# One-core hybrid transformer kernel: block sums in four 32-column tiles, an earlier state-space lead, another order in the first RWKV pair, and unused products ahead of waits

### What is the reference?

```python
# block 1, two layers: 0 has the hybrid mixer, 1 a short convolution
mod = silu(c) @ ada_w[i] + ada_b[i]            # six vectors of 1024: shifts, scales, gates
x = x + g1 * mixer(modulate(rms_norm(x), sh1, sc1))
x = x + g2 * swiglu(modulate(rms_norm(x), sh2, sc2))
# hybrid mixer: attention (8 query heads, 512 latent + 256 context keys) beside a state-space scan
dt = softplus(p_dt + dt_bias);  a = -exp(a_log)
xbc = silu(conv3(p_xbc) + conv_b)              # 6 tiles: 4 of x, 1 of B, 1 of C
a_cs = cumsum(dt * a)                          # per chunk of 128 tokens, both directions
y_diag = (C B^T * mask * exp(a_cs_i - a_cs_j)) @ (x * dt)
out = concat(attention, rms_norm(y * silu(z))) @ w_out
# block 2: RWKV7 mixing (16 heads = 8 pairs) and dilated attention, a cross-attention, an FFN
x = rms_norm(x, final_norm)                    # the input of block 2
k = p_k * (1 + (a - 1) * k_a);  kk = normalized(p_k * k_k)
y = rwkv7_scan(r, decay, k, v, -kk, kk * a)    # chunks, solved by products and level masks
u = rms_norm(h) @ ffn_w1;  h = h + square(relu(u)) @ ffn_w2
```

### What does the change do?

It has four parts.

1. **Block sums.** `block_sums` now does four products, one in each tile of 32 columns: the weights are 32 columns of ones, the moving side is a 128 x 256 piece of ACC, and the 1024 sums stand as rows in the four quarters of bank 6. ACT copies them to ACC_ROWS (`rows_copied`, between the two copies of turned weights), and PE turns them with two products of 128 x 4 (`block_columns`, after the second turn of the step). `block_mod` comes after the third unit of the step.
2. **State-space lead.** The small operations of dt go to the start of the attention steps and into steps 14 and 15 (`softplus_parts` stands ahead of the last three units); the SiLUs of tiles 0 to 2 come before the last copy of the attention output, 3 to 5 after it; the sums of dt * a come right behind the last values, in bank 7. The transposes of x wait for s3, those of B for s4, where all of them waited for s5.
3. **Unused products.** `warm(b, n)` does n products of 128 x 512 whose result nobody reads: 6 ahead of the output projection, 6 ahead of each of the three sublayers of block 1, and 7 ahead of the last feed-forward's second product, 31 in all.
4. **First RWKV pair.** cs, t and km stand ahead of nmax, the reciprocal and nk; PE's transposes wait for kt, and rk is waited for at level 4; `rstd` goes to DIL0[:, 7], and POOL scales one tile of X after the masks of each pair.

```diff
@@ -1313,8 +1320,16 @@
                 if b:
                     pe.wait_ge(blocks_dve.sem, blocks_dve.done(f"b{b - 1}"))
                 pe.wait_ge(aw_used[(KD * b + KD - 1) % AW_SLOTS], (KD * b + KD - 1) // AW_SLOTS + 1)
-                for f in range(KD):
-                    mm = nc.tensor.matmul(bank[6][:, 2 * f:2 * f + 2], ACC[:, b % 2, f * P:(f + 1) * P], ONES[:, 0:2], start=True, stop=True)
+                for j in range(4):
+                    mm = nc.tensor.matmul(PS[32 * j:32 * j + 32, 6, 0:2 * P], ONES[:, 0:32], ACC[:, b % 2, 2 * j * P:2 * (j + 1) * P], start=True, stop=True)
+                mm.then_inc(blocks_pe.sem, blocks_pe.step(f"r{b}"))
+
+            def block_columns(b):
+
+                pe.wait_ge(at_act.sem, at_act.done(f"r{b}"))
+                for c in range(2):
+                    dst = bank[6][:, 0:KD].rearrange("p (j c) -> p j c", c=2)[:, :, c]
+                    mm = nc.tensor.matmul(dst, ACC_ROWS[:, c * P:(c + 1) * P], IDENT[:, 0:P:32], start=True, stop=True)
                 mm.then_inc(blocks_pe.sem, blocks_pe.step(f"b{b}"))
...
@@ -1363,21 +1378,35 @@
                 turn(g, 0)
                 fill(g, range(3, 5))
                 turn(g, 1)
+                for b in ended(g):
+                    block_columns(b)
                 fill(g, range(5, KD))
...
-            pe.wait_ge(cv_act.sem, cv_act.done(f"s{XBC_TILES - 1}"))
-            pe.wait_ge(at_act.sem, at_act.done(f"o{NPAIR - 1}"))
-            pe.wait_ge(blocks_dve.sem, blocks_dve.done(f"b{len(ADA_BLOCKS) - 1}"))
+            pe.wait_ge(cv_act.sem, cv_act.done(f"s{NPAIR - 1}"))
             for c in range(NA):
+                if c == 2:
+                    for b in ended(STEPS):
+                        block_columns(b)
                 for j in range(NPAIR):
                     mm = nc.tensor.transpose(bank[c][:, j * P:(j + 1) * P], XS[:, j, c * P:(c + 1) * P], IDENT)
                 mm.then_inc(ss_pe.sem, ss_pe.step(f"tx{c}"))
             for c in range(NA):
+                if c == 0:
+                    pe.wait_ge(cv_act.sem, cv_act.done(f"s{NPAIR}"))
+                    pe.wait_ge(blocks_dve.sem, blocks_dve.done(f"b{len(ADA_BLOCKS) - 1}"))
...
+            def warm(b, n):
+
+                for _ in range(n):
+                    nc.tensor.matmul(bank[b], ONES, const["chunk_reset"], start=True, stop=True)
...
+            warm(2, 6)
             pe.wait_ge(gn_dve.sem, gn_dve.done("y1"))
...
             def feed_forward(layer):
                 scaled_pe(pe, norm_ffn[layer], SQ_MIX2, 6)
+                warm(5, 6)
...
             scaled_pe(pe, norm_sc, SQ_MIX2, 6)
+            warm(7, 6)
...
                 if i == 0:
-                    pe.wait_ge(rf_dve.sem, rf_dve.done("rk"))
+                    pe.wait_ge(rf_dve.sem, rf_dve.done("kt"))
...
                     if l == 4:
+                        if i == 0:
+                            pe.wait_ge(rf_dve.sem, rf_dve.done("rk"))
...
+            warm(3, 7)
             ff2_products(0, True)
...
+            def conv_out(j):
+
+                act.wait_ge(cv_dve.sem, cv_dve.done(f"c{j}"))
+                for u in range(TA * j // D, min((TA * (j + 1) - 1) // D + 1, AW_SLOTS)):
+                    act.wait_ge(aw_used[u], KD * len(ADA_BLOCKS) // AW_SLOTS)
+                nc.scalar.activation(XS[:, j, 0:T], CONV[j][:, 0:T], ACT.Silu, bias=col("conv_b", j))
+                nc.scalar.activation(XS[:, j, T:TA], CONV[j][:, T + 2:TA + 2], ACT.Silu, bias=col("conv_b", j)).then_inc(cv_act.sem, cv_act.step(f"s{j}"))
...
+            def rows_copied(g):
+
+                for b in ended(g):
+                    act.wait_ge(blocks_pe.sem, blocks_pe.done(f"r{b}"))
+                    if b:
+                        act.wait_ge(blocks_pe.sem, blocks_pe.done(f"b{b - 1}"))
+                    nc.scalar.activation(ACC_ROWS, bank[6][:, 0:2 * P], ACT.Copy).then_inc(at_act.sem, at_act.step(f"r{b}"))
```

```diff
+                if g + 2 == STEPS:
+                    act.wait_ge(dt_in, 48)
+                    nc.scalar.activation(ALOG, ALOG, ACT.Exp).then_inc(dt_act.sem, dt_act.step("aexp"))
+                    act.wait_ge(dt_dve.sem, dt_dve.done("abs"))
+                    nc.scalar.activation(act_flat("e"), act_flat("abs"), ACT.Exp).then_inc(dt_act.sem, dt_act.step("e"))
...
+                    if e == 0:
+                        rows_copied(g)
...
+                if g == STEPS - 1:
+                    act.wait_ge(dt_dve.sem, dt_dve.done("u"))
+                    nc.scalar.activation(act_flat("l"), act_flat("u"), ACT.Ln).then_inc(dt_act.sem, dt_act.step("l"))
+                    act.wait_ge(at_dve.sem, at_dve.done(f"p{STEPS - 1}1"))
+                    for j in range(XBC_TILES // 2):
+                        conv_out(j)
...
-            act.wait_ge(at_dve.sem, at_dve.done(f"p{STEPS - 1}1"))
-            act.wait_ge(blocks_dve.sem, blocks_dve.done(f"b{len(ADA_BLOCKS) - 1}"))
-            for j in range(XBC_TILES):
...
+            rows_copied(STEPS)
+            for j in range(XBC_TILES // 2, XBC_TILES):
+                conv_out(j)
...
+            act.wait_ge(dt_dve.sem, dt_dve.done("tot"))
+            nc.scalar.activation(act_flat("dte"), act_flat("corr"), ACT.Exp).then_inc(dt_act.sem, dt_act.step("dte"))
+            nc.scalar.activation(act_flat("dcy"), bank[7][:, 96:192], ACT.Exp).then_inc(dt_act.sem, dt_act.step("dcy"))
```

```diff
+            def softplus_parts():
+
+                dve.wait_ge(dt_act.sem, dt_act.done("e"))
+                ts(fl("u"), fl("e"), 1.0, None, ALU.add).then_inc(dt_dve.sem, dt_dve.step("u"))
+                dve.wait_ge(dt_dve.sem, dt_dve.done("u"))
+
+                ts(fl("corr"), fl("u"), 1.0, None, ALU.subtract).then_inc(dt_dve.sem, dt_dve.step("d"))
+                dve.wait_ge(dt_dve.sem, dt_dve.done("d"))
...
+                ts(fl("neg"), fl("x"), 0.0, None, ALU.max).then_inc(dt_dve.sem, dt_dve.step("pos"))
+                dve.wait_ge(dt_dve.sem, dt_dve.done("pos"))
...
+            for g in range(STEPS):
+                weights(g)
+                if g + 1 < STEPS:
+                    row_max(g + 1)
+                if g in CONV_STEP:
+                    convolution(CONV_STEP[g])
+                if g == STEPS - 1:
+                    softplus_parts()
+                for n in range(ADA_UPTO[g], ADA_UPTO[g + 1]):
+                    ada_unit(n)
+                    if n == ADA_UPTO[g] + 2:
+                        for b in ended(g):
+                            block_mod(b)
...
+            dve.wait_ge(ss_pe.sem, ss_pe.done("tot"))
+            nc.vector.tensor_copy(fl("acs"), bank[7][:, 0:96]).then_inc(dt_dve.sem, dt_dve.step("acs"))
+            dve.wait_ge(dt_dve.sem, dt_dve.done("acs"))
+            ts(fl("neg"), fl("acs"), -1.0, None, ALU.mult).then_inc(dt_dve.sem, dt_dve.step("less"))
+            tt(fl("corr"), bank[7][:, 96:192], fl("acs"), ALU.subtract).then_inc(dt_dve.sem, dt_dve.step("tot"))
...
+            def decay_sums(pair, at, p_act, p_dve):
...
+            def decayed(at, p_act, p_dve):
+
+                dve.wait_ge(p_dve.sem, p_dve.done("km", at))
                 dve.wait_ge(p_dve.sem, p_dve.done("nk", at))
...
+            decay_sums(0, 0, rf_act, rf_dve)
             key_norm(0, rf_act, rf_dve)
-            decayed(0, 0, rf_act, rf_dve)
+            decayed(0, rf_act, rf_dve)
...
             dve.wait_ge(one_act.sem, one_act.done("root"))
-            nc.vector.reciprocal(YR[:, 2, :], YR[:, 1, :]).then_inc(one_dve.sem, one_dve.step("rstd"))
+            nc.vector.reciprocal(DIL0[:, 7, :], YR[:, 1, :]).then_inc(one_dve.sem, one_dve.step("rstd"))
...
-            pool.wait_ge(one_dve.sem, one_dve.done("rstd"))
-            for k in range(KD):
-                nc.gpsimd.tensor_tensor(X[:, k, :], X[:, k, :], YR[:, 2, :], ALU.mult).then_inc(one_pool.sem, one_pool.step(f"x{k}"))
+            def scaled(k):
+
+                pool.wait_ge(one_dve.sem, one_dve.done("rstd"))
+                nc.gpsimd.tensor_tensor(X[:, k, :], X[:, k, :], DIL0[:, 7, :], ALU.mult).then_inc(one_pool.sem, one_pool.step(f"x{k}"))
...
-            with pool.Fori(0, RW_PAIRS - 1) as i:
+            for i in range(RW_PAIRS - 1):
                 level_masks(i, i, rw_pe, rw_dve, rw_pool)
+                scaled(i)
+            for k in range(RW_PAIRS - 1, KD):
+                scaled(k)
```

105 lines of the change are left out of this document (37 added, 68 removed).

### Where does the old version spend its time?

The page is one execution under the profiler, slowest core; times in us unless marked ns, Lnnn a source line. Parts: engine busy times, 40 slices in busy tenths (PEclk is TensorE's granted clock), DMA queues, the critical chain, the costliest instruction groups (busy, mean ns, idle before and its releaser), DMA issues.

```text
span 2818.8 us, 43450 instructions
## 1 busy us (share of the span) xinstructions
PE 2709.2 (96%) x17761; PEld 1956.3 (69%) x17761; DVE 1663.6 (59%) x2208; ACT 655.8 (23%) x1138; POOL 202.9 (7%) x219
## 2 busy tenths in 40 slices
PE   7899799999999999999989999999989999999998
PEld 4555455888878878888645555575667788788887
DVE  4788676555456665554456666654365675655554
ACT  4233433111010021110133333232341211211102
POOL 2000231000000010000031111110000000100001
PEclk9999899999999999999999999999999999999999
DMA  7475302333323323333211211112123333233332
GB/s 256 150 260 189 100 23 82 97 89 95 95 86 97 90 86 93 97 93 95 70 38 34 58 42 34 34 57 65 43 56 89 91 106 111 68 97 94 93 96 74
DMA packets 394393, 255.53 MB, mean 91 GB/s; under 512 B 19767, under 2 KB 376720, under 8 KB 394128
## 3 DMA queue, kind: packets, MB, share of 16 engines
q1 hardware_dynamic: 391456, 246.78, 29.6%
q0 software_dynamic: 2320, 5.11, 0.6%
q10 hardware_dynamic: 480, 1.64, 0.2%
HBM read 250.61 MB, written 2.10 MB: 90 GB/s over the span
## 4 chain that ended last, share of the span: by engine, by line
PE 83%; DVE 3%; issue 1%; ACT 1%; POOL 0%; DVEq 0%; ACTq 0%; POOLq 0%
PE PS L833 15%; PE PS L834 15%; PE PS L835 15%; PE PS L1636 5%; PE PS L849 3%; PE PS L848 3%; PE PS L1611 3%; PE PS L850 3%; PE PS L1725 1%; PE PS L1617 1%; PE PS L1421 1%; PE PS L1502 1%; PE PS L1841 1%; PE PS L1863 1%; PE PS L1751 1%
## 5 line engine op out<-in xcount | busy, mean ns | idle before, releaser
L859 DVE CAST WH<-W 128x1024 fp32r<-128x1024 f32 x304 | 213.4, 702 | 419.0 <-PE PS L835 373.2
L834 PE MATMUL PS<-XNL,WH 128*128 128x512 f32 x960 | 381.8, 398 | 0.0
L861 DVE TENSOR_TENSOR WL<-W,WH 128x1024 fp32r<-128x1024 f32 x304 | 374.5, 1232 | 10.4
L833 PE MATMUL PS<-HH,WH 128*128 128x512 f32 x672 | 262.1, 390 | 0.2 <-DVE HL L2934 0.2
L834 PE MATMUL PS<-HL,WH 128*128 128x512 f32 x672 | 261.5, 389 | 0.0
L835 PE MATMUL PS<-HH,WL 128*128 128x512 f32 x672 | 261.5, 389 | 0.0
L834 PEld LDWEIGHTS PS<-XNL,WH 128*128 128x128 f32 x960 | 180.8, 188 | 41.6 <-issue 0.5
L833 PE MATMUL PS<-XNH,WH 128*128 128x512 f32 x512 | 202.2, 395 | 0.0
L835 PE MATMUL PS<-XNH,WL 128*128 128x512 f32 x512 | 201.3, 393 | 0.0
L833 PE MATMUL PS<-XN2H,WH 128*128 128x512 f32 x448 | 178.6, 399 | 11.4 <-issue 7.5
L835 PE MATMUL PS<-XN2H,WL 128*128 128x512 f32 x448 | 177.5, 396 | 0.0
(11 more groups left out here) (516 smaller groups left out, 4639.2 us busy)
## 6 DMA issues: line engine op xcount, KB each, us to landing
ARENA<-in_ada_w SPq DMA_DIRECT2D x80, 512.0 KB, 5.3
W<-in_ffn_w SPq DMA_DIRECT2D x64, 512.0 KB, 4.0
W<-in_w_in SPq DMA_DIRECT2D x51, 512.0 KB, 4.0
W<-in_ffn_w_gate SPq DMA_DIRECT2D x44, 512.0 KB, 3.8
W<-in_ffn_w_up SPq DMA_DIRECT2D x44, 512.0 KB, 3.8
W<-in_ffn_w_down SPq DMA_DIRECT2D x32, 512.0 KB, 4.0
W<-in_sc_w_in SPq DMA_DIRECT2D x24, 512.0 KB, 3.8
ARENA<-in_ada_w SPq DMA_DIRECT2D x8, 1024.0 KB, 18.3
```

The source lines that it names most:

```text
L833: nc.tensor.matmul(dst, WH[:, h, c], hi(k), start=(start and k == 0), stop=False)
L834: nc.tensor.matmul(dst, WH[:, h, c], lo(k), start=False, stop=False)
L859: nc.vector.tensor_copy(WH[:, h, :], W[:, s, 0:D]).then_inc(parted, 1)
L861: nc.vector.tensor_tensor(WL[:, h, :], W[:, s, 0:D], WH[:, h, :], ALU.subtract).then_inc(freed[s], 1)
```

### How long did it take before?

| what | value |
|---|---|
| median, lowest, highest of 3 runs | 2822.73, 2822.01, 2824.67 us |
| the profiled execution: its own time, its span | 2820.58 us, 2818.8 us |
| mean granted TensorE clock, share of full | 0.982 |
| busy, share of the span | PE 96%, PEld 69%, DVE 59%, ACT 23%, POOL 7% |
| chain that ended last, share of the span | PE 83%, DVE 3%, issue 1%, ACT 1%, POOL 0% |

### What did the forecast say?

TensorE, busy for 96% of the span, was taken to bound the kernel. Gains of 0.6 + 7.7 + 0.5 + 10.0 = 18.8 us took the profiled 2820.58 to 2801.8, plus 2.15 for the median: 2803.9 us, range 2797.5 to 2812.

### What happened to the run time?

The edit saved 0.72% of the run time.

The changed kernel has a median of 2801.28 us (2798.06 to 2808.55, 5 runs), the kernel before 2822.01 us in the 5 runs beside it: ratio 0.9928, 95% interval 0.9912 to 0.9944. The forecast was 2803.9 us, with a range of 2797.5 to 2812.0. The profiled execution is the median one; its span is 2799.5 us, 19.3 less than before.

The account below looks back on a forecast made before the run.

Parts of the forecast that it names:

- Block sums, 0.6 forecast: In attention, four-tile sums give PE less work; gain 0.6 us, between a loss of 2 and a gain of 3.
- 3 x 0.55: Three of nine blocks lie in the first pair of heads, where PE has no wait; each saves 0.55 us, together 1.6.
- `block_mod`'s own wait: In attention, DVE waits between nothing and 0.6 us for the sums; a microsecond or more would show the forecast wrong.
- Lead, 7.7 forecast: From attention's end to the first scan product: scan starts at 319.5 instead of 327.19, gain 7.7 us, range 5.2 to 10.
- The SiLUs' part: In the lead, the SiLU tiles end at 309.7 instead of 314.87, 5.2 us earlier; alone passed on, the lower end.
- 0.9 + 0.5 behind o3: In the lead behind o3, 0.9 us for the sums with semaphore and 0.5 for the copy, then three SiLU tiles.
- Unused products, 0.5 forecast: Output projection gains 0.15 us, last feed-forward 0.3, the other three sites 0; together 0.5, range -1 to 1.
- The rival in which they run at half clock: All 62 unused passes take 0.86 us each; 17.2 us slower, 2839.9 us; chance 0.03.
- the one in which they do nothing: The clock falls behind the unused products anyway, their excess over idle time is loss of 8.9 us: 2813.3; chance 0.06.
- First pair, 10.0 forecast: First RWKV pair: 2.9 for earlier transposes, 5.5 to the first solve, 1.6 for clock; gain 10.0 us, lower end 7.3.
- 1.8 us of idle is on the good side: PE's 1.8 us wait ahead of the first pair's transposes keeps full clock, judged by a 2.15 us wait at 83.19.
- POOL holding up DVE: Rival: each 1.35 us scaling delays a DVE operation on PE's path, 9.4 us in seven pairs: 2813.3 us; chance 0.04.

Follow-up runs that it names:

- experiment 7: Changed kernel with two unused products ahead of the first RWKV pair and ten more in the last attention step and the lead: 2796.42 us, ratio 0.9906.
- run 10: Changed kernel with all twelve SiLUs behind the last copy of the attention output, rest of the lead as changed: 2807.57 us, ratio 0.9947.
- run 3: Changed kernel with the block sums, their copies, turns and `block_mod`'s place as before, early lead kept: 2802.5 us, ratio 0.9921.
- run 6: Changed kernel with two unused products in PE's wait ahead of the first RWKV pair's transposes: 2799.55 us, ratio 0.9921.
- run 8: Changed kernel with POOL's eight scalings of X ahead of the first masks again, DVE order and wait for kt as changed: 2812.2 us, ratio 0.9966.
- run 1: Changed kernel without its 31 unused products: 2805.49 us, ratio 0.9940.
- run 11: The kernel of experiment 7 with dt * a ahead of the last conditioning unit: 2796.16 us, ratio 0.9907.
- run 12: The kernel of run 11 with the last block's sums in the old form, eight products and no ACT copy: 2796.26 us, ratio 0.9909.
- experiment 9: Changed kernel with DVE's order and PE's wait for rk as before, scalings left behind each pair's masks: 2808.14 us, ratio 0.9954; its table compares first-pair times.
- run 5: The changed kernel measured again with no edit: 2799.18 us, ratio 0.9922.
- run 2: Changed kernel with the first RWKV pair's DVE order, wait for rk and scalings ahead of the masks all put back: 2813.15 us, ratio 0.9961.
- run 4: Changed kernel with the lead as before: dt operations, SiLUs and sums of dt * a back behind attention: 2808.31 us, ratio 0.9948.

### Why was the prediction right, step by step?

The forecast's gain was 18.8 us, and the spans fell by 19.3. That close a match is partly luck: 2.5 of the 19.3 arose where nothing was changed, and the forecast's own terms measure 16.8 in this profile. Its two large terms and their mechanisms held.

**Block sums, 0.6 forecast, 0.66 measured, and the match is luck.** The forecast had 3 x 0.55 from the first pair of heads, less 1.0 for waits in all nine blocks. In the rows two of these three blocks give 0.57 each and the first gives nothing, 1.06 together, since PE waits for ACT's copy of the turned weights (L2258) ahead of the second turn. In the later blocks such a wait takes the saving back as well:

```profile
134.56 0.84 PE L1313 MATMUL PS<-CONST,ARENA 128*128 128x128 f32 x6 [0.67 <-ACT ARENA L2258]
...
200.12 0.85 PE L1313 MATMUL PS<-CONST,ARENA 128*128 128x128 f32 x6 [1.15 <-ACT ARENA L2258]
```

At the start of the last values the gain is 1.3. Then the last values take back 0.6, since more of them are at half clock than before (6.72 us before, 7.30 now, experiment 7):

```profile
297.88 6.72 PE L1348 MATMUL PS<-ARENA 128*64 128x512 f32 x24 [0.95 <-issue]
```

`block_mod`'s own wait, forecast at 0 to 0.6 us, is 0.97 and 1.06 in two of the nine blocks and absent in the other seven. A microsecond or more was one of the forecast's signs of being wrong; it came once, in the first pair of heads, where DVE isn't the slower engine:

```profile
146.82 0.17 DVE L2639 TENSOR_TENSOR MOD<-PS,COLS 128x8 f32<-128x8 f32 x1 [0.97 <-PE PS L1332]
```

The four-tile products take what the forecast took, and there is no drain to be seen around them:

```profile
178.58 0.64 PE L1324 MATMUL PS<-ARENA,CONST 128*32 128x256 f32 x8
179.15 0.87 PE L1313 MATMUL PS<-CONST,ARENA 128*128 128x128 f32 x6
```

Eight passes in 0.64 us (0.7 forecast), with the next product of full width starting 0.57 behind their start. The Trainium skill ("TensorEngine Tiling (Array Packing)", Key Properties) says that a change of the tiling mode drains TensorE; these rows show no idle time and no delay that such a drain would explain.

**Lead, 7.7 forecast, 7.1 to 7.4 measured.** The chain was the forecast's: SiLUs, DMA issue, bytes, C B^T, masks, scan. It had C B^T 11.1 us behind o3 (315.7 - 304.63), and it came 11.16 behind. The SiLUs' part was sized at 5.2 by shifts of rows and is 4.3 to 4.6 in run 10. Inside its 0.9 + 0.5 behind o3 stands ACT's copy of the last sums, which costs 1.2 up to C B^T and can be avoided (run 3). What the forecast didn't have is the clock at C B^T: in runs 6 and 8 it was down there, and the lead would have gained about 5.9, still above the lower end of 5.2.

**Unused products, 0.5 forecast, 0.3 in the stage table, 0.5 to 1.0 in run 1.** They keep the clock at full speed throughout, and that is worth next to nothing, since at three sites DVE's split ends last and at the other two only 8 to 12 passes were slow. The rival in which they run at half clock (2839.9 us) and the one in which they do nothing (2813.3) didn't occur at these sites; runs 11 and 12 showed the first of them at others.

**First pair, 10.0 forecast, 8.4 and 10.0 in two profiles.** By the table of experiment 9, run 5: 2.8 for the transposes' start (2.9 forecast), 5.4 for the way to the solve (5.5), 1.8 for the clock behind it (1.6). The step that was wrong in one profile is "1.8 us of idle is on the good side": the clock fell behind that wait once in six profiles, a case that the forecast had as its lower bound (7.3). The row that it leaned on doesn't bear it either. Behind the wait of 2.15 at 83.19 the clock stayed up in that one profile; over all 14 profiles the same wait was followed by full clock in eight and by half clock in six (runs 1, 2, 3, 4, 7 and 10), which cost 1.7 us each time (3.95 us from the wait's end to the first product of L820, L823 after the change, instead of 2.25).

**POOL holding up DVE**, a rival with 0.04, was not seen: from one pair's transposes to the next, the second to the sixth pair take 61.75 us each before the change, with no scaling beside them, and in both profiles after it, with one. The sign to look for, a DVE operation of double length beside each scaling, can't be there: DVE is idle beside the first seven scalings, and the two operations beside the eighth read PSUM and take 0.69 and 0.68.

**What stays open.** The measured terms sum to 0.66 + 7.40 + 0.31 + 8.4 = 16.8 us in the first profile and 18.4 with run 5's pair. The spans fell by 19.3 and 21.9. The rest lies in stretches whose instructions are the same in both kernels, and is chance or was not traced to a cause: 1.9 us in the first 113, and 2.3 behind the first pair. Of these, 1.7 lie between two of PE's waits in the dilated part, where the clock fell before the change (12.24 us from one wait's end to the other's) and not in the changed kernel (10.54 in both profiles). In runs 8 and 10, which keep most of the change, it is 12.24 and 12.18, and 10.54 in the nine others: the fall happens with the change in place too, and with one profile of the kernel before no more can be said.

### What carries over to other kernels?

Where several engines' chains end at one instruction, undo the parts one by one and both together: here 6.0 and 5.1 made 8.3 at the first solve, because one path had hidden part of the other. Unused products keep the clock up, but count what was slow before paying for them, and put them only where the wait is longer than they are even at half clock. A helper's copy in a queue that the critical chain uses (ACT's copy of the sums) costs its wait as well as its duration. And a wait of about 2 us behind which one trace shows full clock is no proof that the clock stays up there: look at the same wait in several profiles.

### What did the runs show of the hardware?

The two feed-forwards of block 1 have loops that are unchanged in all kernels. From the 15th pass to the last (the 1584th) each takes either 360.3 or 362.6 us, at full granted clock: the second 362.6 in the changed kernel's first profile and 360.3 in run 5. These 2.3 us are more than several of the terms above; what decides between the two paces isn't known.

The same short wait can be followed by either clock: the 1.89 us ahead of the first pair by full clock in six profiles (run 8's among them) and by half clock in one, the 2.15 us ahead of L1236 (L1243 in the changed kernel) by full clock in eight and by half clock in six. The waits of 4.68 and 4.80 ahead of the first pair were followed by half clock in all three profiles that have them.

A DVE operation on two SBUF tensors can take longer while POOL works on SBUF. Before the change, during the scalings of X:

```profile
1450.68 0.68 DVE L3032 TENSOR_TENSOR ARENA<-PS,CONST 128x512 f32<-128x512 f32 x1
...
1451.99 1.75 DVE L3036 TENSOR_TENSOR ARENA<-ARENA,CONST 128x512 f32<-128x512 f32 x1
```

and after it, where POOL is between its masks:

```profile
1438.60 0.68 DVE L3095 TENSOR_TENSOR ARENA<-PS,CONST 128x512 f32<-128x512 f32 x1
...
1439.79 0.68 DVE L3099 TENSOR_TENSOR ARENA<-ARENA,CONST 128x512 f32<-128x512 f32 x1
```

The operation that reads PSUM takes 0.68 in both, the one with both inputs in SBUF 1.75 and 0.68. The one just ahead of it, of the same kind, took 0.78; and the two scalings beside these two took 1.71 each, the six others 1.26 to 1.28, so that POOL is held up as well. Run 8 repeats this (0.92 and 1.75, scalings of 1.72 and 1.71). The Trainium skill ("SBUF — State Buffer", SBUF: two separate sides) describes an exclusive lock between a DVE operation with two SBUF inputs and a GpSimd one that reads SBUF, held by whichever starts first; the durations of this trace fit that. For PE it cost at most the 0.9 us by which the scalings took longer, since PE waited for POOL and not for DVE.
